# Spreading the next tile's projections and key/value build over the current tile's ConvGLU, by generators

### Which function is being tuned?

```python
proj = x @ w_in                   # [c_q 256 | c_kv 256 | k_rot 32 | dq 512 | dk 512 | dv 512]
c_q, c_kv = rms(c_q), rms(c_kv);  k_r = rope(k_rot)
q = rope_part(c_q @ w_uq)                          # 8 heads x 96
k_a, v_a = [c_kv @ w_uk, k_r], c_kv @ w_uv         # head group A; cached rows before the new ones
o_a = attend(q, k_a, v_a);  o_b = diff_attend(dq, dk, dv)   # group B: two softmax maps, 4 heads
h = LN1(ALPHA * x + concat(o_a, o_b) @ w_o)
u = h @ w_up;  z = causal_conv_width3(u, conv_state)        # 2 x 2816 columns
h = LN2(ALPHA * h + (gelu(z_gate) * z_value) @ w_down)
y = h + sigmoid(h @ w_ple_gate + b) * (p @ w_ple_proj)
# outputs: y, c_kv, k_r, dk, dv, and the last two rows of u
```

### What was edited?

`run_tile` is split into two. `front(tile)` holds the load of x, the projections, `build_kv` and the query side, and is a generator with 27 stops in it for a full tile; `build_kv` becomes a generator too, and each prepass group is one (`prepass`). `back(tile, pull)` holds the attention and all after it; it calls `pull()` once after each of the 22 up-projection chunks and once before each of the 6 down-projection groups, which emits one piece of what comes next in the list of work. What is left when `back` ends is emitted then. For this, `front` has a transposed-x tile of its own (`T8f`), and one weight slot of its own (`fslot`) for the four groups of w_in, in the order in0, dk, dv, dq; the ring of three serves the rest. The first projection is copied out of PSUM before its statistics are taken. The halo's 4-byte-element DMAs (conv state in and out) go from the SyncE queue to the GpSimd queue.

```diff
+    FRONT_GROUPS = ["in0", "dk", "dv", "dq"]
+    fslot = sb("wslot_front", [128, SLOT_E], BF16)
     class Feeder:
...
+        def prefetch(self):
+            if self.loaded < self.i + len(self.ring):
+                self._load()
...
+    feeder = Feeder([n_ for n_ in sched if n_ not in FRONT_GROUPS], slots)
+    ffront = Feeder(FRONT_GROUPS, [fslot])
...
+    T8f = sb("T8f", [128, 8, T], BF16)
...
-    stats = [sb(f"st{i}", [128, 16]) for i in range(6)]
+    stats = [sb(f"st{i}", [128, 16]) for i in range(12)]
...
-    def run_tile(tile):
+    def front(tile):
...
+        ffront.prefetch()
+        yield
...
+        for b, (off, nt) in B_:
+            bk = mm_tok(nt, lambda kc: T8f.ap[:, kc, off:off + nt], 8, lambda kc: wv[:, kc, 0:512], 512, [T8fb[b], st_w.buf])
+            copy(dq_f[b].ap[0:nt, :], bk.ap[0:nt, :], reads=[bk.buf], writes=[dq_f[b].buf])
...
+            yield
+        ffront.prefetch()
...
+        for nm, dst in (("dk", dk_f), ("dv", dv_f), ("dq", dq_f)):
+            st_w = ffront.take(nm)
...
+            for b, (off, nt) in B_:
+                bk = mm_tok(nt, lambda kc: T8f.ap[:, kc, off:off + nt], 8, lambda kc: wv[:, kc, 0:512], 512, [T8fb[b], st_w.buf])
+                copy(dst[b].ap[0:nt, :], bk.ap[0:nt, :], reads=[bk.buf], writes=[dst[b].buf])
+                if nm != "dq":
+                    fw.dma("sp", outs[nm][off:off + nt, :], dst[b].ap[0:nt, :], reads=[dst[b].buf], owner=dst[b], final=True)
+                yield
+            ffront.prefetch()
...
+        for _ in build_kv(kvc, blocks, [(ckv_f[b], kr_f[b], dk_f[b], dv_f[b]) for b in range(nb)]):
+            yield
+        if tile["store"] is not None:
+            store_kv(kvc, tile["store"])
...
+    def prepass(item):
...
+        yield
+        for _ in build_kv(kvc, blocks, [(ckv_f[b], kr_f[b], dk_f[b], dv_f[b]) for b in range(2)]):
+            yield
+        store_kv(kvc, scr[g])
+        yield
+
+    def back(tile, pull):
...
         attn_tile(tile, kvc)
...
-                    fw.dma("sp", halo.ap[:, q4 * 11:(q4 + 1) * 11, t2], tile["conv_in"][t2:t2 + 1, q4 * 1408:(q4 + 1) * 1408].rearrange("t (u p) -> p (t u)", p=128),
+                    fw.dma("pool", halo.ap[:, q4 * 11:(q4 + 1) * 11, t2], tile["conv_in"][t2:t2 + 1, q4 * 1408:(q4 + 1) * 1408].rearrange("t (u p) -> p (t u)", p=128),
...
         for c in range(NCH):
             st_w = feeder.take(f"up{c}")
...
+            pull()
...
-                    fw.dma("sp", co[t2:t2 + 1, q4 * 1408:(q4 + 1) * 1408].rearrange("t (u p) -> p (t u)", p=128), halo.ap[:, q4 * 11:(q4 + 1) * 11, t2],
+                    fw.dma("pool", co[t2:t2 + 1, q4 * 1408:(q4 + 1) * 1408].rearrange("t (u p) -> p (t u)", p=128), halo.ap[:, q4 * 11:(q4 + 1) * 11, t2],
...
         for gi, (c0, ncc) in enumerate(DN):
+            pull()
             st_w = feeder.take(f"dn{gi}")
...
+        pending = itertools.chain.from_iterable(gen_for(k_, it_) for k_, it_ in nxt_items)
+        state = {"live": True}
+
+        def pull(pending=pending, state=state):
+            if state["live"]:
+                try:
+                    next(pending)
+                except StopIteration:
+                    state["live"] = False
+        back(tile, pull)
+        while state["live"]:
+            pull()
+        wi = wj
```

More of the change, by code:

```diff
@@ L389, in build, with __init__ @@
         conv_group(f"pl{i}", 2 * 512, [(lambda a: kview(a, 2, 512), w_p_v[:, :, i * 512:(i + 1) * 512])])
+    FRONT_GROUPS = ["in0", "dk", "dv", "dq"]
+    fslot = sb("wslot_front", [128, SLOT_E], BF16)
     class Feeder:
-        def __init__(self):
+        def __init__(self, names, ring):
+            self.names = names
+            self.ring = ring
             self.i = 0
@@ L396, in _load @@
         def _load(self):
-            nm = sched[self.loaded % len(sched)]
+            nm = self.names[self.loaded % len(self.names)]
             scr, n = groups[nm]
-            st = slots[self.loaded % NSLOT]
+            st = self.ring[self.loaded % len(self.ring)]
             fw.dma("sp", st.ap[:, 0:n], scr.ap, reads=[scr.buf], writes=[st.buf])
             self.loaded += 1
+        def prefetch(self):
+            if self.loaded < self.i + len(self.ring):
+                self._load()
         def take(self, name):
-            assert sched[self.i % len(sched)] == name, (sched[self.i % len(sched)], name)
-            while self.loaded < self.i + NSLOT:
+            assert self.names[self.i % len(self.names)] == name, (self.names[self.i % len(self.names)], name)
+            while self.loaded < self.i + len(self.ring):
                 self._load()
-            st = slots[self.i % NSLOT]
+            st = self.ring[self.i % len(self.ring)]
             self.i += 1
             return st
-    feeder = Feeder()
+    feeder = Feeder([n_ for n_ in sched if n_ not in FRONT_GROUPS], slots)
+    ffront = Feeder(FRONT_GROUPS, [fslot])
     XS = [sb("xs", [128, 2, D]) for _ in range(2)]
@@ L415, in build @@
     T8b = [Buf("T80"), Buf("T81")]
+    T8f = sb("T8f", [128, 8, T], BF16)
+    T8fb = [Buf("T8f0"), Buf("T8f1")]
     cqT = sb("cqT", [128, 2, T], BF16)
@@ L535, in build_kv @@
             tr_group([ckv.ap[0:nt, kc * 128:(kc + 1) * 128] for kc in range(2)], [ckv.buf], ckvT.ap[:, :, off:off + nt], [ckvT.buf], nt, 128)
+            dv = srcs[b][3]
+            copy(VB4[0:nt, b, :, 0:128], dv.ap[0:nt, :].rearrange("p (h d) -> p h d", h=H_B), reads=[dv.buf], writes=[kvc["VB"].buf], eng="pool")
+        yield
         for b, (off, nt) in B_:
@@ L548, in build_kv @@
             kA3 = kA.ap.rearrange("p (h d) -> p h d", h=H_A)
-            copy(kA3[0:nt, :, 0:64], bks[b].ap[0:nt, :].rearrange("p (h d) -> p h d", h=H_A), reads=[bks[b].buf], writes=[kA.buf])
+            bk = mm_tok(nt, lambda kc: ckvT.ap[:, kc, off:off + nt], 2, lambda kc: w_uk.ap[:, kc, :], 512, [ckvT.buf, w_uk.buf])
+            copy(kA3[0:nt, :, 0:64], bk.ap[0:nt, :].rearrange("p (h d) -> p h d", h=H_A), reads=[bk.buf], writes=[kA.buf])
             fw.op("pool", lambda e, o=kA3[0:nt, :, 64:96], i=kr.ap[0:nt, :].unsqueeze(1).to_broadcast([nt, H_A, 32]): e.tensor_copy(out=o, in_=i),
                   reads=[kr.buf], writes=[kA.buf])
+        yield
         for b, (off, nt) in B_:
-            bks[b] = mm_tok(nt, lambda kc: ckvT.ap[:, kc, off:off + nt], 2, lambda kc: w_uv.ap[:, kc, :], 512, [ckvT.buf, w_uv.buf])
-        for b, (off, nt) in B_:
-            copy(VA4[0:nt, b, :, 0:64], bks[b].ap[0:nt, :].rearrange("p (h d) -> p h d", h=H_A), reads=[bks[b].buf], writes=[kvc["VA"].buf])
+            bk = mm_tok(nt, lambda kc: ckvT.ap[:, kc, off:off + nt], 2, lambda kc: w_uv.ap[:, kc, :], 512, [ckvT.buf, w_uv.buf])
+            copy(VA4[0:nt, b, :, 0:64], bk.ap[0:nt, :].rearrange("p (h d) -> p h d", h=H_A), reads=[bk.buf], writes=[kvc["VA"].buf])
+        yield
         for hg in range(2):
@@ L772, in attn_tile @@
         subln_all()
-    def run_tile(tile):
+    def front(tile):
         ntok, blocks, pos0 = tile["ntok"], tile["blocks"], tile["pos0"]
-        xsrc, psrc, outs = tile["x"], tile["p"], tile["out"]
+        outs = tile["out"]
         kvc = KVc[tile["idx"] % 2]
-        tile["ld"] = [0]
         nb = len(blocks)
@@ L781, in run_tile @@
         xsb = XSB[tile["par"]]
+        B_ = list(enumerate(blocks))
         if not tile.get("x_loaded"):
[L783 to L787, removed]
+            for b, (off, nt) in B_:
+                fw.dma("sp", xs.ap[0:nt, b, :], tile["x"][off:off + nt, :], writes=[xsb[b]])
+            tile["x_loaded"] = True
@@ L788, in run_tile @@
+        ffront.prefetch()
+        yield
+        for b, (off, nt) in B_:
             for g4 in range(2):
                 tr_group([xs.ap[0:nt, b, (g4 * 4 + j) * 128:(g4 * 4 + j + 1) * 128] for j in range(4)], [xsb[b]],
-                         T8.ap[:, g4 * 4:g4 * 4 + 4, off:off + nt], [T8b[b]], nt, 128)
-        st_w = feeder.take("in0")
+                         T8f.ap[:, g4 * 4:g4 * 4 + 4, off:off + nt], [T8fb[b]], nt, 128)
+            yield
+        st_w = ffront.take("in0")
         wv = st_w.ap.rearrange("p (k n) -> p k n", k=8)
-        for b, (off, nt) in enumerate(blocks):
-            blk = (pos0 + off) // 128
[L795 to L805, removed]
@@ new lines, in front @@
+        sts = {}
+        rr = {}
+        pbk = {}
+        for b, (off, nt) in B_:
+            bk = mm_tok(nt, lambda kc: T8f.ap[:, kc, off:off + nt], 8, lambda kc: wv[:, kc, 0:512], 512, [T8fb[b], st_w.buf])
+            copy(dq_f[b].ap[0:nt, :], bk.ap[0:nt, :], reads=[bk.buf], writes=[dq_f[b].buf])
+            bk2 = mm_tok(nt, lambda kc: T8f.ap[:, kc, off:off + nt], 8, lambda kc: wv[:, kc, 512:544], 32, [T8fb[b], st_w.buf])
+            copy(kr_f[b].ap[0:nt, :], bk2.ap[0:nt, 0:32], reads=[bk2.buf], writes=[kr_f[b].buf])
+            yield
@@ L806, in run_tile @@
+        ffront.prefetch()
+        for b, (off, nt) in B_:
+            sts[b] = newstat()
```

(118 more changed lines are left out.)

### Where does the old version spend its time?

One profiled execution on the slowest core, in us unless ns is written; L12 is line 12 of the kernel. 1 busy time (PEld: TensorE's weight loads), 2 busy tenths in 40 slices (PEclk: granted clock), 3 DMA queues, 4 the chain that ended last, 5 costly groups with the idle time before them and its releaser, 6 DMA issues.

```text
span 12637.7 us, 177217 instructions; the slowest of 8 cores (12564.6 to 12637.7 us)
## 1 busy us (share of the span) xinstructions
PE 7410.3 (59%) x42368; PEld 4080.8 (32%) x42368; DVE 4170.7 (33%) x9773; ACT 5258.4 (42%) x12316; POOL 1499.6 (12%) x5236
## 2 busy tenths in 40 slices
PE   0566666764666667745666677466666773453534
PEld 0333333332333333323333333233333332221322
DVE  0344333333444333334433333344333322111211
ACT  0334444553444455524444555344445551322313
POOL 1111111111111111111111110111111100000000
PEclk9767677667777766677777766777776666565565
DMA  9433333335333333363333333633333336647476
GB/s 152 136 127 117 112 116 113 98 86 104 125 128 123 114 105 98 100 100 124 122 115 113 112 111 92 100 132 116 120 115 107 111 91 108 93 129 106 119 117 95
DMA packets 918711, 1422.47 MB, mean 113 GB/s; under 512 B 437072, under 2 KB 619600, under 8 KB 855888
## 3 DMA queue, kind: packets, MB, share of 16 engines
q1 hardware_dynamic: 859328, 1383.92, 42.0%
q0 software_dynamic: 58384, 27.20, 1.9%
HBM read 1262.52 MB, written 175.53 MB: 114 GB/s over the span
## 4 chain that ended last, share of the span: by engine, by line
PE 42%; DMA 12%; ACT 12%; DVE 12%; issue 11%; SPq 5%; POOL 4%; DVEq 1%; ACTq 0%; POOLq 0%
PE bank L479 11%; PE bank L622 9%; PE bank L653 9%; PE bank L469 6%; PE bank L906 5%; SPq L126 4%; ACT ub L877 4%; PE bank L869 3%; ACT zb L881 2%; POOL ub L876 2%; DMA wslot<-ws_dn 2%; DMA ckv_f<-c_ckv 2%; POOL halo L878 2%; ACT zb L888 1%; DMA y_p<-ybuf 1%
## 5 line engine op out<-in xcount | busy, mean ns | idle before, releaser
L869 PE MATMUL bank<-T,wslot 128*128 128x256 bf16 (+1 forms) x12672 | 1425.0, 269 | 698.6 <-ACT zb L881 427.2
L632 ACT ACTIVATE PT<-bank,bias 128x256 bf16<-128x256 f32 (+3 forms) x2848 | 1216.5, 428 | 928.1 <-PE bank L622 868.0
L869 PEld LDWEIGHTS bank<-T,wslot 128*128 128x128 bf16 x12672 | 1128.2, 100 | 998.1 <-issue 856.2
L906 PE MATMUL bank<-wslot,arena 128*128 128x512 bf16 (+1 forms) x2992 | 775.6, 428 | 945.6 <-DMA wslot<-ws_dn 547.9
L479 PE MATMUL bank<-wslot,T 128*128 128x512 bf16 (+3 forms) x4896 | 1234.6, 412 | 39.5 <-DVE T L293 24.9
L469 PE MATMUL bank<-ident,xs 128*128 128x128 f32 (+1 forms) x1632 | 341.6, 377 | 1385.5 <-DVE xs L525 858.4
L653 PE MATMUL bank<-VBp,PT 128*128 128x129 bf16 (+1 forms) x4096 | 853.8, 299 | 373.2 <-DVE bank L737 313.0
L627 ACT ACTIVATE PT<-bank 128x256 bf16<-128x256 f32 (+2 forms) x2848 | 888.4, 338 | 364.0 <-PE bank L653 140.1
L881 ACT ACTIVATE zb<-bank,cb,cw 128x256 f32<-128x256 f32 (+1 forms) x1584 | 859.9, 543 | 151.7 <-ACT ub L877 5.0
L883 DVE SCALAR_TENSOR_TENSOR zb<-ub,cw,zb 128x256 f32<-128x256 f32 (+1 forms) x1584 | 724.1, 457 | 496.1 <-ACT zb L881 475.9
L636 POOL TENSOR_TENSOR PT<-PT,diag 128x128 bf16<-128x128 bf16 (+1 forms) x1056 | 436.0, 421 | 3417.4 <-ACT PT L632 1996.5
(11 more groups left out here) (161 smaller groups left out, 8807.7 us busy)
## 6 DMA issues: line engine op xcount, KB each, us to landing
wslot<-ws_up SPq DMA_DIRECT2D x792, 512.0 KB, 4.3
wslot<-ws_dn SPq DMA_DIRECT2D x180, 1024.0 KB, 5.9
wslot<-ws_wo SPq DMA_DIRECT2D x72, 1024.0 KB, 7.0
wslot<-ws_gt SPq DMA_DIRECT2D x72, 1024.0 KB, 4.8
KATp<-kvK SPq DMA_DIRECT2D x288, 192.0 KB, 2.5
wslot<-ws_in SPq DMA_DIRECT2D x37, 1088.0 KB, 5.8
wslot<-ws_dq SPq DMA_DIRECT2D x37, 1024.0 KB, 7.5
VAp<-kvVA SPq DMA_DIRECT2D x288, 130.0 KB, 2.7
```

The lines of the kernel that those rows point to most:

```text
L632: e.activation(out=o, in_=i, func=AF.Exp, scale=SC_B, bias=bb), reads=[bk.buf, bias_t.buf], writes=[pt.buf])
L869: e.matmul(out=o, lhsT=l, rhs=r, start=a, stop=z), reads=[st_w.buf] + T8b[0:nb], writes=[bk.buf])
L906: e.matmul(out=o, lhsT=l, rhs=r, start=a, stop=z), reads=[arena.buf, st_w.buf], writes=[accs[b][hf].buf])
```

### What were the times without the change?

| | before |
|---|---|
| time, median of 2 runs | 12729.33 us (12711.06 to 12747.61) |
| the profiled execution's own time | 12639.25 us |
| its span, slowest core | 12637.7 us (cores 12564.6 to 12637.7) |
| PE matmul busy | 7410.3 us (59%) |
| ACT busy | 5258.4 us (42%) |
| DVE busy | 4170.7 us (33%) |
| POOL busy | 1499.6 us (12%) |
| DMA moved | 1422.47 MB, mean 113 GB/s |
| chain that ended last | PE 42%, DMA 12%, ACT 12%, DVE 12%, issue 11%, SPq 5%, POOL 4% |

### What was predicted before the run?

ScalarE and VectorE were taken to bound the up-projection and its tail, TensorE the down-projection. Savings of 840 us over 31 tiles, 280 for conv state and 120 for prepass sum to 1240 us, giving 11490 us, range 11050 to 12050.

### Faster or slower?

The edit cost 2.5% of the run time.

The changed kernel takes 13101.03 us (median of 11 runs, 12937.16 to 13202.11) against 12716.59 us for the kernel before, timed beside it (10 runs). The ratio is 1.0246, with a 95% interval of 1.0183 to 1.0309: slower by about 2.5%, where 10% less was forecast; that it is slower is clear of the noise, that it is so by more than 2% is not. Ratios in this document compare only executions in the faster of the two states that this chip shows, so they differ a little from the quotients of the medians. The profiled execution has a span of 13020.1 us on its slowest core, 382 us above that of before (12637.7 us).

What follows compares the result with a forecast made beforehand.

Steps and rivals of the forecast that it cites:

- 10% less was forecast: Whole kernel: 11490 us predicted, range 11050 to 12050, with chance 0.88 of being faster by over 2%.
- the moved copies on ScalarE and VectorE set the pace: Rival in the follow-up experiments: moved copies and statistics bound the ConvGLU, transfer waits merely replacing copy waits; no chance given.
- was to gain 27 us: Each prompt tile: about 27 us saved net of what returns, or 840 us over 31 tiles.
- the front's stretch of about 60 us would vanish: Prompt tile's front: its own stretch, 58.6 us, is taken away 31 times and its work moved under the ConvGLU.
- 31 of 58 us would come back in the ConvGLU: Up- and down-projection: moved ScalarE work, TensorE work and waiting return 31 of the 58 us per tile.
- 12 us of ScalarE work: Up-projection and its tail: moved ScalarE work, some 12 us a tile, adds in full, its gaps being handshakes.
- 7 us of TensorE work in the down-projection: Down-projection, 21.2 us of TensorE alone: moved TensorE work adds 7 us a tile.
- 12 us of TensorE waiting on late copies and the single slot: ConvGLU: TensorE, in order, waits some 12 us a tile for late copies and the single front slot.
- most of the moved TensorE work: Up-projection and tail (65.8 and 12.0 us, TensorE working 45): only 7 us of moved TensorE work added, in the down-projection.
- the conv state's move to GpSimd gives 280 us: Eight sequences: down-projection weights pass the halo stores once these leave SyncE, 35 us each, 280 us.
- hiding prepass groups gives 120 us: Four samples: 28 pulls cover three to four of 8 prepass groups (164.4 us), 30 us each, 120 us.
- The way in which it was to end slower: ConvGLU: TensorE meets copies queued behind whole chunks and four slot loads; some 20 us more per tile, 13300 us; slower 0.06.

### Why was the prediction wrong?

**Main cause of the outcome.** The work did move under the ConvGLU, but the transfers that it and the next attention need are issued too late, in order, on SyncE. TensorE's waits for the front's weights, the up-projection's weights and the first keys rose from 115 us to 1469 us of the run. With a second front slot, the front's stores put off to its end and the key loads issued ahead of the second layer norm, these waits were 175 us and the kernel took 12176.34 us in place of 13101.03, 0.954 of the time before in place of 1.025. That the moved copies on ScalarE and VectorE set the pace is ruled out as the main cause: they were all still there. An ordinary tile, which was to gain 27 us, lost 8: of these 35 us some 16 lie in the front's old stretch and 19 in the ConvGLU.

**That the front's stretch of about 60 us would vanish: it did not.** A third of it, 20 of 62 us a tile, stayed between the gate and the attention. The front's own time had hidden the load of the first keys and the gate's tail on VectorE; the forecast counted the stretch as removed and never asked what else ran under it. This is the first step that failed. With the key loads issued earlier alone, the stretch fell to 1.8 us and the kernel to a ratio of 1.0065, but 8.6 us came back in the attention behind VectorE's tail, so the omission was worth some 230 us net.

**That 31 of 58 us would come back in the ConvGLU** (12 us of ScalarE work, 7 us of TensorE work in the down-projection, 12 us of TensorE waiting on late copies and the single slot): the window from first up- to last down-projection matmul grew by 49.8 us in place of 31. The term that failed is the 12 us of waiting: in the whole run the single slot cost 566 us (dk, dv, dq), 16 us a tile, and the up weights that stood behind the front's stores 296 us more than before, 8 us a tile. The single slot was named and priced too low; the stores on SyncE were not in the sum at all. A second slot alone brought the ratio from 1.0246 to 0.9894, and the late stores alone to 0.9905. With all three waits gone the window was still 32.7 us above the one before. That this is near the 31 is luck: waits for the slot were counted in the 31 and are gone there, and what had grown was TensorE's busy time, 101.4 us in place of 64.5, while its idle time was 23.3 in place of 27.3. The forecast let most of the moved TensorE work go into TensorE's gaps, but these shrank by 4 us only; and it had no term for the clock: at a mean granted clock of 0.81 in place of 0.97 the up-projection's own matmuls took 50.9 us a tile in place of 42.7.

**That the conv state's move to GpSimd gives 280 us: it gave none.** The forecast took the blocking of SyncE for the cost. With the transfers put back on SyncE alone, the ratio was 1.026 (one run). With the stores left out, the kernel took 0.959 of the time before, some 840 us under the changed one: beside these stores, in 4-byte elements, the down-projection's weights land late, and from GpSimd too. Last up- to last down-projection matmul of a prompt took 103.2 us before the change, 123.6 after it, 98.8 with the transfers back on SyncE, 30.1 without the stores. They cost the kernel before too, so what they explain is the gain that was missed here; to the slower outcome they add at most the 20 us by which this stretch grew in each of four tiles, and 80 us in the samples.

**That hiding prepass groups gives 120 us: the samples took 41 us more.** The stretches ahead of their attention fell from 773.5 to 510.7 us (four samples), but the up-projection stretches grew from 216 to 449 us, and the way from there to the last down-projection matmul by 80 us. With the conv-state stores left out the samples took 1684 us, 402 less than in the changed kernel, and TensorE's longest wait for cached rows fell from 60.2 to 10.6 us, so these stores weigh on the groups that are moved there as well. In three of the changed kernel's up-projections TensorE stands 22 to 38 us behind loads of cached rows; that part is read from the trace and not tested.

**The way in which it was to end slower, 13300 us with a chance of 0.06,** named TensorE meeting late copies and four slot loads. The slot loads were right, for two of the four groups; lock step with the copies was not the main cause. It counted 20 us more a tile, and an ordinary tile took 8 more. The chance was far too small: the single slot, its load emitted right ahead of its use and the stores in the same queue could all be read from the diff.

**What stays open.** Why the clock granted in the up-projection fell, and what of its fall would come back with other edits, no run shows: with all three waits removed that stretch still takes 36 us more than before. Most of the 23.3 us that TensorE is idle a tile in that kernel stand behind copies and other work of ScalarE and VectorE (5.1 us behind one copy of the transposed c_kv alone), which no run changed. The kernels with the halo's transfers on SyncE and without the conv-state stores have too few runs for an interval, and no run stored the conv state in larger elements.

### What carries over to other kernels?

Ahead of moving a stage under another, list what it hides itself: loads that land and queues that drain under it become waits when it goes. In an in-order DMA queue a store that waits for its data holds back every load behind it, so emit stores where their data is long ready, and give the moved stage a second weight slot or its gain is spent on one load after the other. Count TensorE's own time for the moved work too: with the waits gone, that is what was left of the growth. A store in tiny elements wasn't made harmless by another queue: the weight loads landed late beside it from there too.

### What did the runs show of the hardware?

The granted clock in the up-projection stretch of the 24 ordinary tiles fell from a mean of 0.97 to 0.79, where 0.5 and 1.0 are the chip's two levels of 1.2 and 2.4 GHz. It did not come back when the transfers' waits were gone: with all three removed the mean is 0.81. The windows view of that kernel, for the up-projection of tile 14:

```profile
4615.30:4714.10 98.80, 79.25 (x475) 53.81 (x482) 62.77 (x150) 59.63 (x133) 21.90 (x88) 0.73 0.51 166
```

TensorE is busier there than before (79 of 98.8 us, against 45 of 65.8 us at a clock of 0.95), and yet at a lower clock. What a level costs shows in two chunks of 16 matmuls in tile 14 of the changed kernel (start, us, the matmuls, the idle time ahead), with the clock in their windows below them:

```profile
5135.06 3.57 PE L936 MATMUL bank<-T,wslot 128*128 128x256 bf16 x16 [8.39 <-DMA wslot<-ws_up]
...
5140.49 1.91 PE L936 MATMUL bank<-T,wslot 128*128 128x256 bf16 x16
```

```profile
5137.00:5138.40 1.40, 1.40 (x8) 0.96 (x7) 0.35 (x1) 0.00 (x0) 0.00 (x0) 0.50 0.86 334
5140.50:5142.30 1.80, 1.80 (x18) 1.63 (x17) 1.56 (x4) 0.94 (x2) 0.59 (x2) 1.00 0.18 73
```

A chunk takes 1.91 us at the high level and 3.57 at the low one, here after TensorE stood idle for 8.39 us. The mean matmul of this line went from 269 to 291 ns, and to 298 ns with all three edits. Why the clock stays low in a stretch with few waits is not settled by these runs.

Beside eight stores of 5.5 KB each, in 4-byte elements, the other transfers were slow for about 100 us: the DMA engines were 94% busy at 47 GB/s, with 89.2% of their time in the other queue's packets, and key and value stores of 256 to 384 KB landed after 102 to 108 us. GpSimd issues such a store in 1.08 us, SyncE took 6.9 us at the median, and the faster issue did not shorten the stretch (123.6 us from GpSimd, 98.8 from SyncE).
